# Four edits at the joints of an eight-core hybrid layer: where stores are awaited, when a silu runs, how squares are summed, how the last norm is cut

## The edit

V's stores are awaited by VectorE in the first round of the columns instead of by SyncE at the front's end. The silu and the store of the last round's tile come after five plain tiles, not six. The squares of a half are folded from 512 to 128 columns by two adds (GpSimd for three halves, VectorE for the last), and TensorE sums one product of 128 for each half, all after the turns. In the output each half is squared when it is added; it is multiplied by the final gain ahead of the norm; and the scaling by the norm is done by ScalarE on the left half and VectorE on the right.

```diff
 # stage_front, SyncE
             sync.wait_ge(first_landed, 16)
-            for s in range(RING):
-                sync.wait_ge(v_stored[s], 16 * TILES // RING)
 # stage_columns
-        BEFORE_Y = 6
+        BEFORE_Y = 5
...
             def weights_of_tokens():
+                for s in range(RING):
+                    dve.wait_ge(v_stored[s], 16 * TILES // RING)
                 dve.wait_ge(summed, 1)
 # stage_ssd
+        SUMMED_BY_POOL = 3
...
+            for n in range(SUMMED_BY_POOL):
+                pool.wait_ge(squared, n + 1)
+                pool.tensor_tensor(squares[:, n % 2, 0:2 * P], squares[:, n % 2, 0:2 * P], squares[:, n % 2, 2 * P:4 * P],
+                                   ALU.add).then_inc(half_pool, 1)
+                pool.wait_ge(half_pool, n + 1)
+                pool.tensor_tensor(squares[:, n % 2, 0:P], squares[:, n % 2, 0:P], squares[:, n % 2, P:2 * P],
+                                   ALU.add).then_inc(quarter_pool, 1)
...
             def add_squares(n):
                 c, part = halves[n]
-                pe.wait_ge(squared, n + 1)
+                if n < SUMMED_BY_POOL:
+                    pe.wait_ge(quarter_pool, n + 1)
+                else:
+                    pe.wait_ge(quarter_dve, 1)
                 if n == 0:
                     pe.wait_ge(off_done, 3 * GROUPS)
-                for m in range(4):
-                    last = pe.matmul(ps_state[:, c:c + 1], squares[:, n % 2, m * P:(m + 1) * P], keep["one"][:],
-                                     start=(part == 0 and m == 0), stop=(part == 1 and m == 3))
-                last.then_inc(ss_added, 1)
+                pe.matmul(ps_state[:, c:c + 1], squares[:, n % 2, 0:P], keep["one"][:], start=(part == 0),
+                          stop=(part == 1)).then_inc(ss_added, 1)
...
                 last.then_inc(y_turned, 1)
-                if n >= 2:
-                    add_squares(n - 2)
-            for n in range(2 * OWN_TILES - 2, 2 * OWN_TILES):
+            for n in range(2 * OWN_TILES):
                 add_squares(n)
...
             low_part(2 * OWN_TILES - 1)
+            last = (2 * OWN_TILES - 1) % 2
+            dve.wait_ge(squared, 2 * OWN_TILES)
+            dve.tensor_tensor(squares[:, last, 0:2 * P], squares[:, last, 0:2 * P], squares[:, last, 2 * P:4 * P],
+                              ALU.add).then_inc(half_dve, 1)
+            dve.wait_ge(half_dve, 1)
+            dve.tensor_tensor(squares[:, last, 0:P], squares[:, last, 0:P], squares[:, last, P:2 * P],
+                              ALU.add).then_inc(quarter_dve, 1)
 # stage_out, ScalarE, in the loop over tiles n
-                act.wait_ge(added, 2 * (n + 1))
-                if n:
-                    act.wait_ge(squared, n)
-                act.activation(junk[:], x[:, n], ACT.Square, accum_out=ss[:, n:n + 1]).then_inc(squared, 1)
-                act.wait_ge(squared, n + 1)
-                act.activation(rms[:, n:n + 1], ss[:, n:n + 1], ACT.Sqrt, scale=1.0 / D_MODEL,
+                for c in range(2):
+                    cut, m = slice(c * HALF, (c + 1) * HALF), 2 * n + c
+                    act.wait_ge(added, m + 1)
+                    if m >= 2:
+                        act.wait_ge(squared, m - 1)
+                    act.activation(junk[:, cut], x[:, n, cut], ACT.Square, accum_out=ss[:, m:m + 1]).then_inc(squared, 1)
+                act.wait_ge(ss_done, n + 1)
+                act.activation(rms[:, n:n + 1], ss[:, 2 * n:2 * n + 1], ACT.Sqrt, scale=1.0 / D_MODEL,
                                bias=keep["eps"][:]).then_inc(rms_done, 1)
-                act.wait_ge(normed, n + 1)
-                act.dma_start(out_dst[n], x[:, n]).then_inc(stored[n], 16)
+                act.wait_ge(rstd_done, n + 1)
+                act.wait_ge(weighed_done, 2 * n + 1)
+                act.activation(weighed[:, n, 0:HALF], weighed[:, n, 0:HALF], ACT.Copy,
+                               scale=rstd[:, n:n + 1]).then_inc(normed_left, 1)
+                act.wait_ge(normed_left, n + 1)
+                act.wait_ge(normed_right, n + 1)
+                act.dma_start(out_dst[n], weighed[:, n]).then_inc(stored[n], 16)
 # stage_out, VectorE, in the loop over tiles n and halves c
                     dve.tensor_tensor(x[:, n, cut], x[:, n, cut], attn_part[:, c], ALU.add).then_inc(added, 1)
+                    dve.wait_ge(added, m + 1)
+                    dve.tensor_tensor(weighed[:, n, cut], x[:, n, cut], final[:, cut], ALU.mult).then_inc(
+                        weighed_done, 1)
+                dve.wait_ge(squared, 2 * (n + 1))
+                dve.tensor_tensor(ss[:, 2 * n:2 * n + 1], ss[:, 2 * n:2 * n + 1], ss[:, 2 * n + 1:2 * n + 2],
+                                  ALU.add).then_inc(ss_done, 1)
                 dve.wait_ge(rms_done, n + 1)
                 dve.reciprocal(rstd[:, n:n + 1], rms[:, n:n + 1]).then_inc(rstd_done, 1)
                 dve.wait_ge(rstd_done, n + 1)
-                dve.scalar_tensor_tensor(x[:, n], x[:, n], rstd[:, n:n + 1], final[:], ALU.mult,
-                                         ALU.mult).then_inc(normed, 1)
+                dve.wait_ge(weighed_done, 2 * (n + 1))
+                dve.tensor_scalar(weighed[:, n, HALF:D_MODEL], weighed[:, n, HALF:D_MODEL], rstd[:, n:n + 1], None,
+                                  ALU.mult).then_inc(normed_right, 1)
```

More of the change, by code:

```diff
@@ L92, with stage_front @@
 K_RING = 4
-def stage_front(nc, sem, io, keep, staging, x_low, h_hi, h_lo, dt_raw, first_w, first_hi, first_lo, dram, k_stored):
+def stage_front(nc, sem, io, keep, staging, x_low, h_hi, h_lo, dt_raw, first_w, first_hi, first_lo, dram, k_stored,
+                v_stored):
     CW, CHUNKS, PER = ADA_W, 2 * D_MODEL // ADA_W, ADA_W // P
@@ L170, in stage_front @@
         hi_stored, lo_stored = k_stored
-        v_stored = [sem(f"fr_v_stored{s}") for s in range(RING)]
         ada_w = io["ada_w"].rearrange("o (k p) (m c) -> p (o k) m c", p=P, c=CW)
@@ L764, in channel_products, with stage_columns @@
     return last
-def stage_columns(nc, sem, io, keep, h_hi, h_lo, dt_raw, first_w, first_hi, first_lo, dram, own_landed, y_stored, out_stored, k_stored):
+def stage_columns(nc, sem, io, keep, h_hi, h_lo, dt_raw, first_w, first_hi, first_lo, dram, own_landed, y_stored, out_stored, k_stored,
+                  v_stored):
     NB, W_RING, HI_RING, SMALL_BANKS = len(BLOCKS), 4, 3, 2
@@ L1624, in stage_ssd @@
                  "inner_done", "y_off", "off_done", "y_diag", "skip_done", "y_sum", "y_turned", "y_gated", "squared",
+                 "half_pool", "half_dve", "quarter_pool", "quarter_dve",
                  "ss_added", "ss_done", "hi_done", "lo_done")
@@ L1628, in stage_ssd @@
          inner_done, y_off, off_done, y_diag, skip_done, y_sum, y_turned, y_gated, squared,
+         half_pool, half_dve, quarter_pool, quarter_dve,
          ss_added, ss_done, hi_done, lo_done) = [sem("ow_" + x) for x in names]
@@ L2655, in stage_out @@
         rms_y, rstd_y = sb("rms_y", [P, OWN_TILES]), sb("rstd_y", [P, OWN_TILES])
-        ss, rms, rstd = sb("ss", [P, OWN_TILES]), sb("rms", [P, OWN_TILES]), sb("rstd", [P, OWN_TILES])
+        ss, rms, rstd = sb("ss", [P, 2 * OWN_TILES]), sb("rms", [P, OWN_TILES]), sb("rstd", [P, OWN_TILES])
+        weighed = sb("weighed", [P, 2, D_MODEL])
         ps_attn = [ctx.enter_context(nc.psum_tensor(f"ou_ps_attn{n}", [P, 2 * HALF], F32)) for n in range(OWN_TILES)]
@@ L2659, in stage_out @@
         names = ("gate_landed", "final_landed", "hi_done", "low_done", "y_rms", "y_rstd", "whole_added",
-                 "attn_done", "ssd_scaled", "ssd_added", "attn_gated", "added", "squared", "rms_done", "rstd_done",
-                 "normed")
+                 "attn_done", "ssd_scaled", "ssd_added", "attn_gated", "added", "squared", "ss_done", "rms_done", "rstd_done",
+                 "weighed_done", "normed_left", "normed_right")
         (gate_landed, final_landed, hi_done, low_done, y_rms, y_rstd, whole_added,
-         attn_done, ssd_scaled, ssd_added, attn_gated, added, squared, rms_done, rstd_done,
-         normed) = [sem("ou_" + a) for a in names]
+         attn_done, ssd_scaled, ssd_added, attn_gated, added, squared, ss_done, rms_done, rstd_done,
+         weighed_done, normed_left, normed_right) = [sem("ou_" + a) for a in names]
         x_landed = [sem(f"ou_x_landed{n}") for n in range(OWN_TILES)]
@@ L2802, in build @@
         k_stored = [[nc.alloc_semaphore(name=f"k_{a}_stored{s}") for s in range(K_RING)] for a in ("hi", "lo")]
+        v_stored = [nc.alloc_semaphore(name=f"v_stored{s}") for s in range(RING)]
         def sem(name):
@@ L2848, in build @@
             stage_front(nc, sem, io, keep, staging, x_low, h_hi, h_lo, dt_raw, first_w, first_hi, first_lo, dram,
-                        k_stored)
+                        k_stored, v_stored)
             reuse_semaphores()
             own = stage_columns(nc, sem, io, keep, h_hi, h_lo, dt_raw, first_w, first_hi, first_lo, dram, own_landed,
```

(2 more changed lines are left out.)

## The computation

```python
def hybrid_layer(...):                     # cut to what matters here
    h = rms_norm(x, norm_g) * (1 + sc) + sh
    p = h @ w_in                           # k, v, xbc, dt | q, gate, z
    xbc = silu(dwconv_centred(xbc_raw, conv_w, conv_b))
    o_l = blocked_attention(q_l, [k_l, k_c], [v_l, v_c])
    y_l = bidir_ssd(...) + d_skip[:, None] * xs
    # merge_heads
    y_a = o_l * silu(g_attn)
    y_s = rms_norm(y_l * silu(z), ssd_norm_g)
    out = concatenate([y_a, y_s], -1) @ w_out
    return x + gate * out

return rms_norm(hybrid_layer(...), final_g)
```

## The kernel as it stood

| what | value |
|---|---|
| measured, median of 3 | 927.22 us |
| the profiled execution's own time | 930.44 us |
| span of its slowest core | 928.6 us |
| spans of the eight cores | 910.9 to 928.6 us |
| mean granted TensorE clock of the cores | 0.928 to 0.959 of full |
| PE busy | 842.0 us (91%) |
| DVE busy | 645.5 us (70%) |
| ACT busy | 398.0 us (43%) |
| POOL busy | 164.3 us (18%) |

### Its profile

The page is one execution under the profiler, slowest core; times in us unless marked ns, Lnnn a source line. Parts: engine busy times, 40 slices in busy tenths (PEclk is TensorE's granted clock), DMA queues, the critical chain, the costliest instruction groups (busy, mean ns, idle before and its releaser), DMA issues. The chain is left out here.

```text
span 928.6 us, 11710 instructions; the slowest of 8 cores (910.9 to 928.6 us)
## 1 busy us (share of the span) xinstructions
PE 842.0 (91%) x4353; PEld 616.6 (66%) x4353; DVE 645.5 (70%) x851; ACT 398.0 (43%) x725; POOL 164.3 (18%) x152
## 2 busy tenths in 40 slices
PE   4777799978999999999999977888899999999996
PEld 1267799976889888888888875555534444444365
DVE  1467999533475877777787564798476677778977
ACT  2365675432242654365435432101125555556431
POOL 0010110000100000000000000100304566666830
PEclk9989988877889999999999997999599999999998
DMA  7975221233248546554765266791460373200021
GB/s 213 316 240 163 64 64 58 63 86 96 54 108 158 148 114 176 123 171 108 177 141 167 88 182 197 275 262 73 85 184 26 119 191 116 52 13 11 6 88 49
DMA packets 111523, 116.60 MB, mean 126 GB/s; under 512 B 7753, under 2 KB 96873, under 8 KB 109291
## 3 DMA queue, kind: packets, MB, share of 16 engines
q1 hardware_dynamic: 94603, 98.55, 39.5%
q10 hardware_dynamic: 16864, 17.30, 5.4%
HBM read 89.32 MB, written 26.51 MB: 125 GB/s over the span
## 5 line engine op out<-in xcount | busy, mean ns | idle before, releaser
L761 PE MATMUL cm_acc<-h_hi,cm_w_hi 128*128 128x512 f32 (+1 forms) x320 | 118.7, 371 | 0.0
L762 PE MATMUL cm_acc<-h_lo,cm_w_hi 128*128 128x512 f32 (+1 forms) x320 | 117.8, 368 | 0.0
L2536 DVE TENSOR_REDUCE at_top<-ps_ssd 128x2 f32<-128x1024 f32 (+1 forms) x80 | 86.4, 1115 | 40.4 <-PE ps_ssd L2338 40.2
L2484 ACT ACTIVATE at_prob<-at_ps_s 128x512 f32<-128x512 f32 x144 | 82.0, 595 | 72.5 <-PE at_ps_s L2318 70.1
L1344 DVE SCALAR_TENSOR_TENSOR cm_y<-cm_cells,cols,cm_y 128x2336 f32<-128x2336 f32 x40 | 105.9, 2648 | 0.4
L763 PE MATMUL cm_acc<-h_hi,cm_w_lo 128*128 128x512 f32 (+1 forms) x280 | 104.7, 374 | 0.0
L2271 POOL TENSOR_TENSOR at_sum_pool<-at_sum_pool,at_prob 128x1024 f32<-128x1024 f32 x32 | 79.6, 2487 | 62.8 <-ACT at_prob L2484 62.4
L2366 PE MATMUL at_ps_o<-at_prob,at_v 128*64 128x512 f32 x288 | 72.2, 609 | 0.0
L762 PEld LDWEIGHTS cm_acc<-h_lo,cm_w_hi 128*128 128x128 f32 x320 | 60.4, 189 | 9.5
L761 PEld LDWEIGHTS cm_acc<-h_hi,cm_w_hi 128*128 128x128 f32 x320 | 60.4, 189 | 9.5
L1305 POOL TENSOR_TENSOR cm_cells<-cm_cells,cm_halo 128x14 f32<-128x14 f32 (+1 forms) x40 | 8.8, 253 | 294.8 <-ACT cm_cells L1148 294.8
(11 more groups left out here) (318 smaller groups left out, 2040.8 us busy)
## 6 DMA issues: line engine op xcount, KB each, us to landing
cm_w_raw<-in_w_in_dram SPq DMA_DIRECT2D x27, 512.0 KB, 8.3
xb_t<-cm_y ACTq DMA_DIRECT2D x10, 1152.0 KB, 4.8
ow_xb<-xb_t SPq DMA_DIRECT2D x8, 1280.0 KB, 7.8
staging<-in_ada_w_dram SPq DMA_DIRECT2D x4, 2048.0 KB, 24.6
x_low<-in_x_t_dram SPq DMA_DIRECT2D x4, 2048.0 KB, 20.4
ou_early_raw<-in_w_out_dram SPq DMA_DIRECT2D x12, 512.0 KB, 7.1
first_w<-in_w_in_dram SPq DMA_DIRECT2D x9, 512.0 KB, 7.8
cm_pair<-cs_rows SPq DMA_DIRECT2D x16, 256.0 KB, 9.7
```

The lines of the kernel that those rows point to most:

```text
L761: pe.matmul(bank, w_hi[:, k], h_hi[:, k, tok:tok + width], start=(k == 0), stop=False)
L762: pe.matmul(bank, w_hi[:, k], h_lo[:, k, tok:tok + width], start=False, stop=False)
L2484: act.activation(pair_of(st.m, u // 2)[:, u % 2], ps_s[:, (u % 2) * HEADS_Q:(u % 2 + 1) * HEADS_Q], ACT.Exp).then_inc(exp_done, 1)
L2536: dve.tensor_reduce(top[:, r:r + 2, x:x + 1], pair, AX.X, ALU.max).then_inc(chunk_top, 1)
```

## Expected

The prediction took the kernel to be bound, where the edits act, by a chain of dependent steps, not throughput. Gains: 927.2 - 6.1 = 921.1 us; with 0.3 allowed for a later wait, 921.4 us, range 917.5 to 925.5.

## Measured

Change in run time: -0.69%.

| | before | after |
|---|---|---|
| median of the timed runs | 927.43 us | 921.63 us |
| ratio, with its 95% interval | | 0.9931 (0.9906 to 0.9956) |
| the profiled execution's own time | 930.44 us | 916.58 us |
| span of its slowest core | 928.6 us | 914.6 us |
| spans of its eight cores | 910.9 to 928.6 us | 899.5 to 914.6 us |

The account below looks back on a forecast made before the run.

Parts of the forecast that it names:

- the two largest terms: Last convolution's silu and store moved earlier, 3.1 us gained; squares' sums ending sooner after the last Square, 2.5 us gained.
- The silu ran late behind a plain tile: Last convolution: silu can run from about 549.85, not 553.02, and its store go out at 552.05; 3.1 us gained.
- Nothing else holds the load: Last convolution: the next stage's first block load waits only for the last tile's store to land, and TensorE for it.
- A later wait absorbs little: Whole kernel: 0.3 us allowed for what a later wait absorbs of the summed gains.
- The squares' products end the scan: TensorE's 24 squares matmuls, 5.12 us, precede the copy at 661.33; afterwards sums end at about 658.8; 2.5 us gained.
- The output by halves: Output norm, last tile: Square and scaling fall from 1.06 and 1.28 to about 0.65 us each; net 0.4 us gained.
- V's stores: Front's end: SyncE issues K's stores until 203.85, later than V's last would land; 0.1 us gained.
- The clock as the way to the other side: Before attention: thinner TensorE work might keep 1.2 GHz another 18 us, losing about 9 us, for 930 us.

## Review

### Why the prediction was right

The forecast was 921.4 us, 917.5 to 925.5, within 2%; measured were 921.63 us and a ratio of 0.9931 (0.9906 to 0.9956), some 6 us less. That the two times lie 0.2 us apart is luck: the interval is 2.3 us wide to each side, and of the two largest terms one was 0.8 us too small and the other 0.6 us too large. The main cause is that four chains of waits, each ending a stage or starting the next, became shorter, and that the largest is the last tile's silu and store, moved ahead of a plain tile: from the end of the last tap (VectorE's last step of the convolution) to the issue of the scan's first block load the median over the eight cores fell from 11.9 to 7.9 us. With this one line alone the kernel took 923.46 us against 928.55 us, ratio 0.9969 (0.9942 to 0.9995).

- **The silu ran late behind a plain tile (one of gate or z), 3.1 us to gain: right, mis-sized low.** Over 40 cores of five kernels with the old place the distance from tap to load has a median of 11.6 us, over 24 cores of three kernels with the new place 8.1 us; in the pair of traces it is 3.9 us less. What held the silu was more than the tile's own work: on each of the 40 cores ScalarE stood still for 2.5 to 5.3 us (median 3.5) ahead of the sixth plain tile, until the store of an earlier one had left its buffer, of which there are two. Core 7 of the kernel before:

```profile
552.24 0.39 ACT L1182 ACTIVATE cm_small_out<-cm_small 128x256 f32<-128x256 f32 x1 [2.84 <-DMA z_t<-cm_small_out]
```

  The forecast put the silu 1.8 us behind the tap, as it took the fifth plain tile's time from this one core, where ScalarE had waited 3.55 us for the last weights. On 15 of the 24 cores that tile is out of the way before the tap ends, and the silu starts 0.03 to 0.15 us after it. What ends the wait there is VectorE's convolution. Whether more buffers would have done as well wasn't tried.
- **Nothing else holds the load: wrong on some cores.** SyncE must see a 4 KB store of the gate row landed before it comes to the barrier between the stages, and this now goes out beside the tile's store, where it used to go 1.5 us or more ahead of it. On the 24 cores with the early silu it waited 0.9 to 1.0 us where the row's store was issued ahead of the tile's or at most 0.2 us behind (15 cores), 1.7 to 2.1 us where it was 0.3 to 0.5 us behind (3 cores), and 3.6 to 4.8 us where it was 0.6 to 1.0 us behind (6 cores). On those six cores the load went out 1.7 to 2.3 us after the tile's store had landed, on the other 18 at most 0.5 us. In the profile after, this was core 3, the slowest: 4.8 us of wait, and its load went out 10.6 us after the tap, not 7.9. The Trainium skill's page "DMA: Bandwidth & Descriptors", section "Queues, rings and completion order", says that the increment of a semaphore lands only after every earlier write of that DMA engine, across its queues; by that rule a small store pays for a large one ahead of it, and these waits agree. They don't tell it from a small store whose own data is held up behind the large one's. That the row's store in another place would free the cores wasn't tried.
- **A later wait absorbs little, 0.3 us: nothing speaks against it, but 0.3 us can't be told.** From the last tap to the last addition to y, near the scan's end, the 40 cores took 98.0 us on average (standard error 0.5) and the 24 cores 94.2 us (0.7). The kernels differ among themselves: with the silu alone moved it was 96.5 us, with the whole change 93.6 and 92.5 us. In the timed runs the silu alone saved 3.9 us on the average of the eight cores, so no large part was taken back.
- **The squares' products end the scan, 2.5 us to gain: right, mis-sized high.** From the start of the last addition to y to the copy of the sums the median fell from 10.3 to 8.4 us, 1.9 us (2.1 us on core 7). The step behind ScalarE's last Square, two adds by VectorE and one short product, was forecast at 1.5 us and held: 1.52 us on 18 of the 32 cores with the fold, and 1.8 us on the other 14, where VectorE's first add took 0.67 instead of 0.48 us. The third half's product, which waits for GpSimd, ends within 0.05 us of VectorE's last add, so one product is left. The term that missed is the time of the last Square: the forecast has it end 6.4 us after the start of the last addition to y, and on the 32 cores it was 6.8 us. With only the order changed and no fold, the distance was 10.0 us, so the fold brings 1.6 of the 1.9 us. Folding alone left no mark on the time that its interval could tell (1.0011, 0.9968 to 1.0054): the distance is shown, its share of the total is not.
- **The output by halves, 0.4 us: right.** 27.35 us became 26.98 us on every core. On core 7 the halves make the last stretch, from the start of VectorE's last addition to the store's issue, 0.8 us shorter (3.75 to 2.95 us), and the multiplies put ahead of it in VectorE's queue take back 0.4 us. Alone it was 1.0035 (0.9994 to 1.0076), far too coarse for 0.4 us.
- **V's stores, 0.1 us: right.** The front's end is set by K's stores; 1.85 us from the last of them to the next stage became 1.77 us. This edit wasn't tried alone.
- **The clock as the way to the other side, 930 us: did not happen.** The danger was that thinner work of TensorE before attention keeps it at 1.2 GHz for longer. The joint before attention lies at 1.2 GHz with and without the fold, and attention took 232.7 us on average over 32 cores of either kind. Core 7 of the kernel before and then of the kernel after, with the granted clock third from the end:

```profile
655.00:660.00 5.00, 5.00 (x26) 5.00 (x25) 1.64 (x3) 1.89 (x3) 0.00 (x0) 0.50 0.00 0
...
670.00:675.00 5.00, 5.00 (x8) 1.49 (x8) 2.45 (x2) 0.24 (x1) 1.85 (x1) 0.50 1.02 248
675.00:680.00 5.00, 5.00 (x14) 1.63 (x12) 3.02 (x3) 0.36 (x1) 0.00 (x0) 0.85 0.97 311
```

```profile
645.00:650.00 5.00, 1.89 (x7) 1.55 (x7) 2.48 (x6) 1.89 (x3) 2.53 (x4) 0.50 0.00 0
650.00:655.00 5.00, 3.59 (x7) 1.24 (x7) 2.21 (x5) 0.00 (x0) 4.61 (x3) 0.50 0.72 160
655.00:660.00 5.00, 5.00 (x13) 1.59 (x13) 3.65 (x3) 0.29 (x1) 4.39 (x3) 0.87 0.98 202
```

  TensorE was less busy there (1.89 us of 5 against 5.00), and yet this core's clock was at the lower level for 13.6 us instead of 23.9, added up from such stretches on both sides. From 20 us before the copy of the sums to 30 us behind it, over the 32 cores with the fold the mean is 14.4 us, over the 32 without it 17.1 us. Attention is no shorter for it on average; why the clock came back earlier is open.

What stays open is how the total divides. The distances add up to 6.3 us; the whole measured 0.9931, and once more 0.9957 (0.9923 to 0.9991). Everything but the silu gave 0.9959 (0.9922 to 0.9996), so the slowest core's time doesn't separate it from the whole; the mean of the eight cores does, with 4.7 us saved by the whole, 2.3 us without the silu, and 3.9 us by the silu alone, each to about 1 us. So within the whole the silu's line is worth 2.4 us and the other three edits 2.3 us by these times; that the silu is the largest part rests on the distances, 3.1 to 3.9 us against 1.9, 0.4 and 0.1, and on what it saved alone.

### What to carry to other kernels

At a joint between stages, ask which store the next stage's first load waits for, and let nothing stand ahead of it in its engine's queue that could come after, above all nothing that itself waits for a buffer; then look at what small transfer, awaited at the same joint, now runs beside it. Judge edits of a few microseconds by the distance between two near events on every core: here the output's repeats to 0.02 us and the squares' with the fold to 0.3 us, and the one from tap to load, which ranges from 7.0 to 10.6 us with the new place, needs all eight cores. The times need an interval of 0.3 to 0.4% even over ten or more runs. Of a chain that several engines share, shorten the part that ends last and read again who ends it: after the fold it is VectorE's last add, with the third half's product, which waits for GpSimd, ending within 0.05 us of it.

### What the runs showed of the hardware

A 4 KB store on SyncE's queue took 3.6 us and more of waiting when it was issued 0.6 us or more behind a 1,152 KB store on ScalarE's queue, and 1.0 us when issued up to 0.2 us behind it; the two queues don't shield each other.

TensorE's granted clock had a third value on six cores of the trace before, 0.81 for some 150 us, beside 0.5 and 1.

GpSimd's add of 256 elements took 0.72 to 0.73 us, but 1.17 us where it ran beside VectorE's subtraction of two SBUF tiles, and its add of 128 elements 0.45 to 0.46 or 0.78 us:

```profile
643.22 0.73 POOL L1714 TENSOR_TENSOR ow_squares<-ow_squares 128x256 f32<-128x256 f32 x1 [50.23 <-ACT ow_squares L1902]
...
644.32 0.72 DVE L2026 TENSOR_TENSOR ys<-ow_gated,ys 128x512 fp32r<-128x512 f32 x1
...
646.56 0.82 DVE L2026 TENSOR_TENSOR ys<-ow_gated,ys 128x512 fp32r<-128x512 f32 x1 [0.70 <-ACT ys L1898]
```

The 1.17 us add began at 644.45, just behind VectorE's subtraction at 644.32. VectorE's next one, at 646.56, took 0.82 us, where the kernel before has 0.68, and GpSimd was already at work then. The Trainium skill's page "SBUF — State Buffer", section "SBUF: two separate sides", has it that a VectorE operation with two SBUF inputs and a GpSimd operation that reads SBUF share one pair of ports: whichever starts first takes it for the whole instruction, and the other blocks. The rows agree in direction. A full block until VectorE's end at 645.04 would make the add 0.59 + 0.73 = 1.32 us; the row has 1.17, and spans on GpSimd are rough.
